# Neighbourhood attention: two heads at a time, with weight buffers and biases put where tokens are no longer read

## What was changed

The scores of two heads go to PG and PM in one step, the matmuls of the two alternating, so every second step has scores for a pair and the steps between have none. The exponentials of both heads follow in the same step; scores, transposes and copies now take PM in turns, and the products with the values come in steps 4, 6, 8 and 9, with four NPT buffers. In the output of the linear attentions the last four heads are worked in pairs too. The two "spread" raw buffers open after P_GV1, not after LAST_HS, and three of the eight biases are loaded then, each into blocks of tokens that later pieces don't read. One of the two "keys" buffers becomes a fifth buffer for high halves and takes no raw piece any more. The columns of the gate vectors are transposed ahead of the queries, into the same use of PM. The diff, cut to its core:

```diff
-JOINS = [("spread", LAST_HS, P_GATE[-1]), ("keys", P_NV[1], NP), ("na", P_G[0] + 9, P_PR[-1]), ("bias", P_GATE[-1], NP),
+JOINS = [("spread", P_GV1, P_GATE[-1]), ("keys", P_NV[1], NP), ("na", P_G[0] + 9, P_PR[-1]), ("bias", P_GATE[-1], NP),
          ("gates", P_PR[-1], NP)]
 ROOM_OF = {RING + 2 * n + j: name for n, (name, _, _) in enumerate(JOINS) for j in range(2)}
 UNTIL = {RING + 2 * n + j: until for n, (_, _, until) in enumerate(JOINS) for j in range(2)}
-
-SLOT, BEFORE, NTH_LOAD = {}, {}, {}
+UNTIL[RING + 3] = -1
+
+
+HI_OF, HI_BEFORE = {}, {}
+_high_free = [(-1, k) for k in range(RING)] + [(P_NV[1] + 1, RING)]
+_users = {}
+for _p in HIGHS:
+    _high_free.sort()
+    _, _k = _high_free.pop(0)
+    HI_OF[_p], HI_BEFORE[_p] = _k, _users.get(_k)
+    _users[_k] = _p
+    _high_free.append((_p + 1, _k))
...
-    _free.sort(key=lambda f: f[0])
+    _free.sort(key=lambda f: (f[1] in SPREAD and _e[0] != "w", f[0]))
     _at, _k = _free.pop(0)
+    OPEN_FROM[_e] = _at
...
-        _ahead = {7: 2, 12: 2, 13: 3, 14: 3, 19: 2, 20: 3}.get(_e[1], 1) if _e[1] <= P_G[0] else 3
+        _ahead = {7: 2, 12: 2, 13: 3, 14: 3, 19: 2, 20: 3}.get(_e[1], 1) if _e[1] <= P_G[0] else 3 if _e[1] <= P_G[2] else 4
         if _e[1] in P_UP[1:4]:
             _ahead = _e[1] - (P_PR[-1] if _e[1] == P_UP[1] else P_OUT[0])
-        SPLIT_AT.append(0 if _e[1] in RAW_ONLY else max(_e[1] - _ahead, _from))
+        SPLIT_AT.append(0 if _e[1] in RAW_ONLY else max(_e[1] - _ahead, _from, (HI_BEFORE[_e[1]] or 0) + 1 if _e[1] > P_G[2] else 0))
...
+BIAS_AT = {}
+for _h, _at in enumerate([P_GV1 + 1] * 3 + [LAST_HS + 1] * 5):
+    _e = next(e for e in STREAM if OPEN_FROM[e] >= _at)
+    if _h > 4:
+        _e = STREAM[STREAM.index(_e) + _h - 4]
+    BIAS_AT.setdefault(_e, []).append(_h)
...
-           + [f"s{h}" for h in range(8)] + ["dn"])
-PM_USES = ([f"kd{c}" for c in range(6)] + ["qt", "oa", "nq", "gt"] + [f"pt{h}" for h in range(8)] + ["ot0", "mt0", "mt1"]
+           + [f"s{h}" for h in range(0, 8, 2)] + ["dn"])
+PM_USES = ([f"kd{c}" for c in range(6)] + ["qt", "oa", "nq"] + [f"pt{h}" for h in range(8)] + ["ot0", "mt0", "mt1"]
...
+PV_AT = [4, 6, 8, 9]
...
-        raw_place = [raw_at + k * COLS * 4 for k in range(RING)] + [chunk(0), chunk(7) + NAT * 4]
+        raw_place = [raw_at + k * COLS * 4 for k in range(RING)] + [chunk(0) + 2 * P * 4, chunk(8) + 2 * P * 4]
...
-        HI = [at(f"HI{k}", hi_at + k * COLS * 4, [P, COLS], F32R) for k in range(RING)]
+        HI = [at(f"HI{k}", hi_at + k * COLS * 4 if k < RING else raw_place[RING + 3], [P, COLS], F32R) for k in range(RING + 1)]
...
-        NS = [at(f"NS{k}", wk + k * 3072, [P, NAT]) for k in range(2)]
-        NPT = [at(f"NPT{k}", wk + (6144, 9216, 16384)[k], [P, NAT]) for k in range(3)]
-        O = at("O", wk + 12288, [P, 8, P])
+        NS = [at(f"NS{k}", wk + k * 2560, [P, NAT]) for k in range(2)]
+        NPT = [at(f"NPT{k}", wk + (5120, 7680, 14336, 16896)[k], [P, NAT]) for k in range(4)]
+        O = at("O", wk + 10240, [P, 8, P])
...
-        PAIRS = [at(f"PAIR{j}", chunk(15) if j == 7 else chunk(j) + 1024, [P, 2, 256]) for j in range(8)]
-        GATES, GG = PAIRS[0:6], PAIRS[6:8]
-        BIAS = [at(f"BIAS{h}", chunk(8 + h) if h < 7 else ss_at, [P, NAT]) for h in range(8)]
+        by_block = lambda ap: ap.rearrange("p (a b) -> p a b", b=P)
+        GONE = at("GONE", hs_at, [P, 16, T])
+        GATES = [GONE[:, 2 * (j // 2):2 * (j // 2) + 2, (4, 1)[j % 2] * P:(4, 1)[j % 2] * P + 256] for j in range(6)]
+        GG = [GONE[:, 6 + 2 * j:8 + 2 * j, 4 * P:6 * P] for j in range(2)]
+        BIAS = [GONE[:, r:r + 5, q * P:(q + 1) * P] for r, q in ((0, 0), (5, 0), (10, 0), (6, 1), (11, 1), (6, 2), (11, 2))]
+        BIAS.append(by_block(at("BIAS7", ss_at, [P, NAT])[:, :]))
...
-                        sp.wait_ge(unit_done, UNITS_TO[LAST_HS])
+                        sp.wait_ge(unit_done, UNITS_TO[P_GV1])
...
-                if e[0] == "w" and P_G[1] <= e[1] < P_G[1] + 4:
-                    j = e[1] - P_G[1]
-                    if j == 3:
-                        sp.wait_ge(pm_done, PM_AT["oa"] + 1)
-                    for h in (2 * j, 2 * j + 1):
-                        sp.dma_start(BIAS[h][:, :], bias[h]).then_inc(x_bias_ld[j], 16)
+                if e in BIAS_AT:
+                    for h in BIAS_AT[e]:
+                        sp.wait_ge(unit_done, UNITS_TO[P_GV1 if h < 3 else LAST_HS])
+                        if h == 7:
+                            sp.wait_ge(pm_done, PM_AT["oa"] + 1)
+                        sp.dma_start(BIAS[h], by_block(bias[h])).then_inc(x_bias_ld[h // 2], 16)
...
-                for h, (tile, rows) in enumerate(HEADS):
-                    to = PM[:, head_cols(h)]
-                    pe.matmul(to, A[:, PLACE[h], :], VO[:, h // 4, (h % 4) * P:(h % 4 + 1) * P], start=True, stop=False)
-                    pe.matmul(to, QD[0][rows, tile, :], SS[rows, tile, 0, :], start=False, stop=False)
-                    last = pe.matmul(to, QD[1][rows, tile, :], SS[rows, tile, 1, :], start=False, stop=True)
+                for group in ((0,), (1,), (2,), (3,), (4, 5), (6, 7)):
+                    heads = [(PM[:, head_cols(h)], h) + HEADS[h] for h in group]
+                    for to, h, tile, rows in heads:
+                        pe.matmul(to, A[:, PLACE[h], :], VO[:, h // 4, (h % 4) * P:(h % 4 + 1) * P], start=True, stop=False)
+                    for d in range(2):
+                        for to, h, tile, rows in heads:
+                            last = pe.matmul(to, QD[d][rows, tile, :], SS[rows, tile, d, :], start=False, stop=(d == 1))
                 last.then_inc(pm_done, 1)
 
             def attend(k):
 
-                if k < 8:
+                if 1 <= k <= 8:
+                    pe.wait_ge(p_scaled, k)
+                    if k % 2:
+                        pe.wait_ge(pg_free, PG_AT[f"s{k - 1}"] + 1)
+                    turn(f"pt{k - 1}", [NS[(k - 1) % 2][:, n * P:(n + 1) * P] for n in range(5)])
+                if k in PV_AT:
+                    pair = PV_AT.index(k)
+                    pe.wait_ge(pt_ready, 2 * pair + 2)
+                    for n in range(5):
+                        for h in (2 * pair, 2 * pair + 1):
+                            last = pe.matmul(PV[ROWS[h % 2], pair * P:(pair + 1) * P], NV[:, n, h * 64:(h + 1) * 64],
+                                             NPT[h % 4][:, n * P:(n + 1) * P], start=(n == 0), stop=(n == 4))
+                    last.then_inc(pv_done, 1)
+                if k < 8 and k % 2 == 0:
                     take_pg(f"s{k}")
                     if k == 0:
                         pe.wait_ge(nq_ready, 1)
                         pe.wait_ge(nk_ready, 8)
                         pe.wait_ge(nv_ready, 10)
-                    rows = ROWS[k % 2]
+                    pe.wait_ge(pm_free, PM_AT[f"pt{k - 1}" if k else "nq"] + 1)
                     for lo, hi in ((0, HALF), (HALF, NAT)):
-                        last = pe.matmul(PG[:, lo:hi], NQ[rows, k // 2, :], NK[rows, k // 2, lo:hi], start=True, stop=True)
-                    last.then_inc(pg_done, 1)
-                if 1 <= k <= 8:
-                    pe.wait_ge(p_scaled, k)
-                    turn(f"pt{k - 1}", [NS[(k - 1) % 2][:, n * P:(n + 1) * P] for n in range(5)])
-                if k >= 3 and k % 2:
-                    pair = (k - 3) // 2
-                    pe.wait_ge(pt_ready, 2 * pair + 2)
-                    for n in range(5):
-                        for h in (2 * pair, 2 * pair + 1):
-                            last = pe.matmul(PV[ROWS[h % 2], pair * P:(pair + 1) * P], NV[:, n, h * 64:(h + 1) * 64],
-                                             NPT[h % 3][:, n * P:(n + 1) * P], start=(n == 0), stop=(n == 4))
-                    last.then_inc(pv_done, 1)
+                        for m in range(2):
+                            last = pe.matmul(SCORES[m][:, lo:hi], NQ[ROWS[m], k // 2, :], NK[ROWS[m], k // 2, lo:hi],
+                                             start=True, stop=True)
+                            if hi == NAT:
+                                last.then_inc(pg_done if m else even_done, 1)
...
+                    pe.wait_ge(ada_used, NADA - len(ADA_PE))
+                    take_pm("nq")
+                    pe.transpose(PM[0:KD, HALF:HALF + P], MOD[:, 16:24], IDENT)
+                    pe.transpose(PM[0:KD, HALF + P:HALF + 2 * P], MOD[:, 40:48], IDENT)
...
-                if n >= RING:
-                    act.wait_ge(unit_done, UNITS_TO[HIGHS[n - RING]])
+                if HI_BEFORE[p] is not None:
+                    act.wait_ge(unit_done, UNITS_TO[HI_BEFORE[p]])
+                elif HI_OF[p] == RING:
+                    act.wait_ge(pm_done, PM_AT["oa"] + 1)
...
-            def attend(k):
-                if k == 0:
-                    high_part(P_G[2])
-                if k < 8:
-                    act.wait_ge(max_ready, k + 1)
```

(84 more changed lines are left out.)

## The program it belongs to

```python
mod = silu(c) @ w_ada + b_ada                      # six vectors: shift, scale, gate, twice
h = rmsnorm(x, norm1_w) * (1 + scale1) + shift1
p = h @ w_in                                       # 1024 x 8736, split into the branches' parts and the gates
o_na  = neighborhood_attention(na_q, na_k, na_v, rpb)   # 8 heads of 64, windows of 8 x 16 on a grid 64 wide
o_gla = gla_branch(...)                            # bidirectional gated linear attention
o_hg  = hgrn2_branch(...)                          # the same with other gates
g_na, g_gla, g_hg = split(sigmoid(gates))
merged = g_na * (o_na @ w_proj_na) + g_gla * (o_gla @ w_proj_gla) + g_hg * (o_hg @ w_proj_hgrn)
x = x + gate1 * (merged @ w_out)
h = rmsnorm(x, norm2_w) * (1 + scale2) + shift2
x = x + gate2 * ((silu(h @ w_ffn_gate) * (h @ w_ffn_up)) @ w_ffn_down)
return rmsnorm(x, final_norm_w)

def neighborhood_attention(q, k, v, rpb):          # per head
    s = (q * 64 ** -0.5) @ k_band + bias           # masked by columns
    return softmax(s) @ v_band
```

## Where the time went without the edit

| | before |
|---|---|
| median of 3 runs | 564.07 us |
| the profiled execution | 563.98 us, span 562.2 us on the slowest core |
| cores | 560.3 to 562.2 us, granted TensorE clock 0.995 to 0.997 |
| TensorE busy | 538.5 us, 96% |
| VectorE busy | 406.8 us, 72% |
| ScalarE busy | 317.7 us, 57% |
| DMA | 117.88 MB, 210 GB/s on average |

### Its profile

One profiled execution on the slowest core, in us unless ns is written; L12 is line 12 of the kernel. 1 busy time (PEld: TensorE's weight loads), 2 busy tenths in 40 slices (PEclk: granted clock), 3 DMA queues, 4 the chain that ended last, 5 costly groups with the idle time before them and its releaser, 6 DMA issues.

```text
span 562.2 us, 9273 instructions; the slowest of 8 cores (560.3 to 562.2 us)
## 1 busy us (share of the span) xinstructions
PE 538.5 (96%) x3700; PEld 471.3 (84%) x3700; DVE 406.8 (72%) x633; ACT 317.7 (57%) x412; POOL 15.2 (3%) x18
## 2 busy tenths in 40 slices
PE   5898999999999999999999999999999999999994
PEld 1287899888876898899999999787997889999883
DVE  3287756898776665588677954877689568999883
ACT  5543443423325463664645346876995378888851
POOL 0000000000000000001222100000000000000000
PEclk9999999999999999999999999999999999999998
DMA  8978895731340435515422229999999999999951
GB/s 249 337 251 247 240 282 192 220 83 51 112 128 24 143 120 150 182 44 161 150 76 76 59 91 264 335 303 330 317 298 317 344 311 342 332 346 312 339 191 37
DMA packets 21938, 117.88 MB, mean 210 GB/s; under 512 B 2168, under 2 KB 6664, under 8 KB 9096
## 3 DMA queue, kind: packets, MB, share of 16 engines
q1 hardware_dynamic: 21896, 117.30, 66.0%
HBM read 116.76 MB, written 0.53 MB: 209 GB/s over the span
## 4 chain that ended last, share of the span: by engine, by line
PE 80%; DVE 6%; ACT 5%; DMA 5%; issue 2%; SPq 0%; ACTq 0%; DVEq 0%
PE BANK L601 58%; PE PG L704 5%; DMA XT<-in_xt 3%; PE PG L731 2%; PE PM L718 2%; ACT HI L942 2%; DMA RAW<-in_stream 2%; PE PG L748 2%; PE PG L775 2%; PE BANK L660 1%; DVE XT L1323 1%; PE BANK L678 1%; DVE LO L544 1%; PE PG L797 1%; PE BANK L833 1%
## 5 line engine op out<-in xcount | busy, mean ns | idle before, releaser
L544 DVE TENSOR_TENSOR LO<-RAW,HI 128x2048 fp32r<-128x2048 f32 x72 | 162.0, 2257 | 17.9 <-ACT HI L942 16.7
L601 PE MATMUL BANK<-HI,HS 128*128 128x256 f32 x880 | 162.1, 286 | 1.6 <-DVE LO L544 1.2
L942 ACT ACTIVATE HI<-RAW 128x2048 fp32r<-128x2048 f32 x72 | 136.1, 1894 | 24.8 <-DMA RAW<-in_stream 16.6
L601 PEld LDWEIGHTS BANK<-HI,HS 128*128 128x128 f32 x880 | 137.0, 192 | 4.7 <-issue 2.4
L601 PE MATMUL BANK<-LO,HS 128*128 128x256 f32 x440 | 124.4, 283 | 0.0
L601 PE MATMUL BANK<-HS,HI 128*128 128x512 f32 (+1 forms) x384 | 110.9, 366 | 0.0
L601 PEld LDWEIGHTS BANK<-LO,HS 128*128 128x128 f32 x440 | 84.3, 192 | 0.0
L601 PEld LDWEIGHTS BANK<-HS,HI 128*128 128x128 f32 x384 | 69.7, 188 | 10.3 <-issue 0.2
L601 PE MATMUL BANK<-HS,LO 128*128 128x512 f32 (+1 forms) x192 | 69.6, 362 | 0.0
L1292 DVE CUSTOM_DVE_ANT_0 RAW<-RAW,CB 128x1024 f32<-128x1024 f32 x36 | 44.1, 1224 | 30.8 <-DMA RAW<-in_stream 29.8
L601 PE MATMUL BANK<-HI,H2H 128*128 128x256 f32 x168 | 48.7, 290 | 0.0
(11 more groups left out here) (273 smaller groups left out, 787.6 us busy)
## 6 DMA issues: line engine op xcount, KB each, us to landing
RAW<-in_stream SPq DMA_DIRECT2D x100, 1024.0 KB, 11.1
XT<-in_xt SPq DMA_DIRECT2D x4, 1024.0 KB, 13.0
BIAS<-in_bias SPq DMA_DIRECT2D x8, 320.0 KB, 9.4
RAW<-in_stream SPq DMA_DIRECT2D x2, 512.0 KB, 6.1
G<-gate_rows SPq DMA_DIRECT2D x2, 512.0 KB, 11.8
CSTG<-in_cst SPq DMA_DIRECT2D x1, 640.0 KB, 6.2
CB<-in_c SPq DMA_DIRECT2D x1, 512.0 KB, 4.2
XO<-in_xo SPq DMA_DIRECT2D x1, 512.0 KB, 12.2
```

Of the source, the lines that this page charges most:

```text
L544: ins = engine.tensor_tensor(part(LO, k, *c), part(RAW, k, *c), high_cols(p, *c).bitcast(F32), ALU.subtract)
L601: last = pe.matmul(to, l, r, start=(k == 0 and m == 0), stop=(k == n - 1 and m == 2))
L942: F(high_cols(p, 0, width), part(RAW, k, 0, width), ACT.Copy).then_inc(hi_done, 1)
```

## On the chip

Change in run time: +1.7%.

The changed kernel takes 574.69 us (median of 10 runs, 572.38 at the lowest) where the kernel before takes 564.37 us in the same comparison. The ratio is 1.0169, with an interval of 1.0149 to 1.0189: slower by 1.7%, about 9.5 us. The ratio leaves out executions in which a die was granted a much lower clock, so it is not the quotient of the medians. The profiled execution took 575.29 us; its slowest core, core 6, has a span of 573.5 us, and the same core had 561.7 us before.

What follows compares the result with a forecast made beforehand. TensorE was taken to bound the attention stage, if transfers keep up: 4.2 us from scores plus 1 from outputs, less 1.5 of waits, net about 4, plus about 1 given back late, gives 559.2 us, range 555.5 to 562.5.

Steps and rivals of the forecast that it cites:

- The saving on TensorE: Attention stage: a pair of scores falls from 2.54 to about 1.5 us, four pairs save about 4.2; regrouped outputs perhaps 1.
- The step that failed first: Ahead of the attention: 2 MB of weights and 1 MB of biases move into idle transfer time, about 9 us.
- The second step that failed: Start of the attention: next pair waits until ScalarE has copied the transposes from PM; 1.5 us charged for first two pairs.
- The term of about 1 us to be given back late: Late chain: the 11.20 us wait for a weight buffer shrinks by about 1 us through the earlier transfers.
- The forecast of the lost weight buffer: Weight transfers: one buffer is lost to high halves, a cost that the earlier loads were expected to cover; no separate size.
- the strongest rival: Attention and late stage: serial order exposes 2 us per pair and lost buffer starves late stage, about 567 us; slower 0.09.
- the rival that the serial chain of a pair exposes 2 us: Attention: scores of both heads, exponentials, transposes, copy in series expose 2 us per pair; part of the slower case, 0.09.

## Afterwards

### Why the prediction was wrong

The forecast was 559.2 us, faster by about 5; measured was a ratio of 1.0169, slower by about 9.5 us. The main cause is the place of three bias loads in the DMA queue: they stand ahead of a weight load that TensorE needs next, and that alone is 1.4 to 1.5 of the 1.7%.

**The saving on TensorE was right, and a little larger than forecast.** The scores of two heads were put at about 1.5 us instead of 2.54; the trace shows 1.28 at full clock. Pairing in the outputs of the linear attentions was put at perhaps 1 us and gave 1.66. The Trainium skill, "TensorEngine Tiling (Array Packing)", section "Key Properties", says that different tiles can load weights and multiply in parallel; this trace agrees, with 1.28 us for the two heads in the two row halves.

**The step that failed first: that transfers moved into an idle stretch are only a gain.** The prediction counted 2 MB of weights and 1 MB of biases as 9 us of transfer time gained, because the DMA share from 285 to 300 us was 0.10. But a load is not placed in a mean. The three biases were issued at 252.76 us, and from 252 to 264 us the share was already 0.53 before the change: the piece whose end opens their place also frees the buffer of the first key piece. So they came to stand ahead of that key piece's load, the one that TensorE was about to need. It was issued 2.05 us behind the first of them, shared the DMA engines with them, and took 10.47 us to its high half instead of 5.85. TensorE stood idle for 5.1 us, and behind the gap its mean granted clock was 0.76 from 270 to 276 us. With the three biases issued some 28 us later and nothing else changed the ratio falls from 1.0169 to 1.0023, and in a kernel with four buffers for high halves the same move takes it from 1.0276 to 1.0134.

**The second step that failed: 1.5 us for waits.** With the biases out of the way the kernel is still only even with the one before, at 1.0023, though TensorE has 5.0 + 1.7 = 6.7 us less to do. The prediction saw one chain, that the next scores wait for ScalarE to empty PM, and charged it with 1.5 us for the first two pairs. On core 6 of that kernel those two waits are 1.2 and 2.4 us (on five of the eight cores the second is 0.9 to 1.2), and there are waits that the prediction did not see: 1.4 us for a low half that stands behind the work of two heads on VectorE, 1.3 for scaled scores. That is 6.3 us from 340 to 410 us where the kernel before has 2.5. Behind the gap of 2.4 us TensorE was granted less for a while (a mean of 0.77 from 360 to 375 us): core 6 has 0.988 over the span there, as against 0.995 before, about 4.0 us of clock lost. Later TensorE waits 1.8 us ahead of the output product and 2.2 at the norm, where the kernel before waits only 1.3 at the norm. Over the whole time from 100 us on, core 6 waits 11.3 us instead of 4.3: 7.0 more in waits and 4.0 in clock, less the 6.7 saved, is 4.3 us, and its span grew by 566.1 - 561.7 = 4.4. That these waits eat the saving follows from the traces; no run removed them one by one.

**The term of about 1 us to be given back late did not come.** It rested on a row of 11.20 us in the late chain, read as a wait for a weight buffer. That row is a load in transfer, and TensorE was busy for 11.74 of 12 us beside it, so there was no wait of that length to shorten.

**The forecast of the lost weight buffer was off too.** It was counted as a cost only, and the strongest rival named had it starve the late stage. With the fifth buffer for high halves undone and its space given back to weights, the changed kernel became slower, from 1.0169 to 1.0276; by the traces because pairs need the fifth buffer: with four, TensorE waits 7.2 us for low halves from 340 to 410 us, with five 1.4. The pairing alone, in the old buffers, measured 1.0139. For that kernel the rival that the serial chain of a pair exposes 2 us had the size right: 11.8 us of waits there instead of 2.5 are 2.3 us more for each of four pairs. Half of them, 5.8 us, are for low halves behind the work of two heads on VectorE, which neither forecast nor rival named; 4.5 are for ScalarE to empty PM.

**The sum of the changed kernel.** Pairing alone costs 1.4%; the fifth high buffer gains 1.1% with pairs; three biases ahead of the key load cost 1.4 to 1.5%; the early spread buffers show nothing: together 1.7 to 1.8%, measured 1.69%.

### What to carry to other kernels

Idle transfer time over a stretch does not say that a load can be put there: look for the next load that somebody waits for, and put the early ones behind it in the queue. That holds above all when the event that opens the room for the early loads also releases the urgent one. When two units of work are merged for one engine, the engines that serve it get their work in a burst as well, and the operand that the first engine needs next stands behind that burst unless it has been made one step ahead. So a deeper buffer and the merging have to be judged together, for either alone can be a loss. A gap of a few microseconds in TensorE costs more than its length when a lower clock follows.

### What had not been expected of the hardware

Three loads of 320 KB ahead of a load of 1 MB brought it from 5.85 to 10.47 us to its high half, with further loads behind it; without the three, 6.3 us. The biases go into blocks of 128 tokens here, and the page counts 15240 instead of 6664 packets under 2 KB; the kernel with the three biases issued later has the same 15240 and a ratio of 1.0023, so the smaller packets alone are not the cost. Whether they lengthen the delay of the load behind them was not tried. Behind a gap of 2.38 us a pair of scores took 374.37 - 371.87 = 2.50 us, almost twice the 1.28 of the next pair; the granted clock from 372 to 374 us was 0.50.
